# Softmax division moved from the probabilities to the head outputs, with the value products turned round

### What does this kernel compute?

```python
def _window_attention(q, k, v, kc, vc, sink):
    ...
    p = jax.nn.softmax(jnp.concatenate([s_loc, s_ctx, s_sink], axis=-1), axis=-1).astype(v.dtype)
    nk = 3 * A_BLOCK
    o = (jnp.einsum('bngrqk,bnkgd->bnqgrd', p[..., :nk], vw)
         + jnp.einsum('bngrqc,bcgd->bnqgrd', p[..., nk:nk + L], vc))
    return o.reshape(B, S, H * dh)
```

### What does the change do?

The exponentials are turned and multiplied with the values without being divided. In the value products the turned probabilities (128 x 128) are now the stationary operand and the values (64 columns) the moving one, so that the result has queries as rows. VectorE then divides a whole tile of 8 heads by its row sums in one operation, out of PSUM into the place of the queries (`qk`), and TensorE turns the result back in four transposes, after which ScalarE copies it to `oT` as before, two pairs later than before.

```diff
                     def probs_T(m):
                         i, c = PAIRS[l][m]
-                        pe.wait_ge(S["probs_scaled"], at("probs_scaled", m + 1))
+                        pe.wait_ge(S["probs"], at("probs", m + 1))
...
-                        for k in range(k0, NT):
-                            for side in range(2):
-                                v0 = HD * (side if br == 0 else 2 * c + side)
-                                last = nc.tensor.matmul(bank[i % 2][HD * side:HD * (side + 1), P * c:P * (c + 1)],
+                        for side in range(2):
+                            v0, h0 = HD * (side if br == 0 else 2 * c + side), P * c + HD * side
+                            for k in range(k0, NT):
+                                last = nc.tensor.matmul(bank[i % 2][:, h0:h0 + HD],
+                                                        a["PT"][:, m % 2, side, P * k:P * (k + 1)],
                                                         a["v"][:, k, v0:v0 + HD],
-                                                        a["PT"][:, m % 2, side, P * k:P * (k + 1)],
                                                         start=(k == k0), stop=(k == NT - 1))
                         if c == 3:
                             last.then_inc(S["heads_out"], 1)
+
+                    def heads_turn(i):
+                        pe.wait_ge(S["heads_scaled"], at("heads_scaled", i + 1))
+                        for c in range(4):
+                            last = nc.tensor.transpose(bank[i % 2][:, P * c:P * (c + 1)],
+                                                       a["qk"][:, i, P * c:P * (c + 1)], ident[:, :])
+                        last.then_inc(S["heads_turned"], 1)
...
                         probs_T(m)
                         if m >= 1:
                             values(m - 1)
+                        i, c = PAIRS[l][m]
+                        if c == 2 and i >= 1:
+                            heads_turn(i - 1)
                     values(nm - 1)
+                    heads_turn(nq - 1)
...
                     def out_copy(i):
-                        act.wait_ge(S["heads_out"], at("heads_out", i + 1))
+                        act.wait_ge(S["heads_turned"], at("heads_turned", i + 1))
...
-                        if c == 1 and i >= 1:
+                        if c == 3 and i >= 1:
                             out_copy(i - 1)
...
-                    def probs_scale(m):
-                        i, c = PAIRS[l][m]
-                        lo, n = 0 if i < LT else SEQ, 8 * i + 2 * c
-                        dve.wait_ge(S["probs"], at("probs", m + 1))
-                        link(v.reciprocal(a["rinv"][:, n:n + 2], a["rsum"][:, n:n + 2]))
-                        for side in range(2):
-                            sc = a["S"][:, m % NS, side, lo:512]
-                            last = v.tensor_scalar(sc, sc, a["rinv"][:, n + side:n + side + 1], None, ALU.mult)
-                        last.then_inc(S["probs_scaled"], 1)
+                    def heads_scale(i):
+
+                        heads = slice(8 * i, 8 * i + 8)
+                        dve.wait_ge(S["probs"], at("probs", 4 * i + 4))
+                        link(v.reciprocal(a["rinv"][:, heads], a["rsum"][:, heads]))
+                        dve.wait_ge(S["heads_out"], at("heads_out", i + 1))
+                        v.tensor_tensor(a["qk"][:, i, 0:512].rearrange("p (h d) -> p h d", d=HD),
+                                        bank[i % 2][:, :].rearrange("p (h d) -> p h d", d=HD),
+                                        a["rinv"][:, heads].unsqueeze(2).broadcast_to([P, 8, HD]), ALU.mult)\
+                            .then_inc(S["heads_scaled"], 1)
...
                         if m + 1 < nm:
                             score_max(m + 1)
-                        probs_scale(m)
+                        i, c = PAIRS[l][m]
+                        if c == 1 and i >= 1:
+                            heads_scale(i - 1)
+                    heads_scale(nq - 1)
```

More of the change, by code:

```diff
@@ L246, in signals @@
         return dict(bias_turned=nbias, bias_ready=nbias, prep_var=NT, prep_std=NT, prep_qk=NT, qk_T=NT + nq, qk_copied=NT + nq,
-                    scores=na, score_max=na, probs=na, probs_scaled=na, probs_T=na, probs_copied=na,
-                    heads_out=nq, heads_copied=nq)
+                    scores=na, score_max=na, probs=na, probs_T=na, probs_copied=na,
+                    heads_out=nq, heads_scaled=nq, heads_turned=nq, heads_copied=nq)
     if kind in ("gla0", "gla1"):
```

### What did one profiled run look like?

One profiled execution on the slowest core, in us unless ns is written; L12 is line 12 of the kernel. 1 busy time (PEld: TensorE's weight loads), 2 busy tenths in 40 slices (PEclk: granted clock), 3 DMA queues, 4 the chain that ended last, 5 costly groups with the idle time before them and its releaser, 6 DMA issues. The chain is left out here.

```text
span 3738.4 us, 28411 instructions
## 1 busy us (share of the span) xinstructions
PE 3090.4 (83%) x9458; PEld 1504.2 (40%) x9458; DVE 1916.9 (51%) x4302; ACT 801.3 (21%) x2176; POOL 1024.9 (27%) x938
## 2 busy tenths in 40 slices
PE   6989898999987777777777777799989987777776
PEld 4444554444442232232222222444558663232222
DVE  1474333111267667676766765355341257676654
ACT  2354332100211111111111111234231021111111
POOL 0011221000024444444444444110220004444443
PEclk8999999999999999999999999999999999999999
DMA  5113513221249999999999999522524429999997
GB/s 200 36 37 105 194 68 130 73 90 56 71 181 421 421 421 418 417 412 417 412 421 413 408 421 421 226 61 93 212 78 130 144 85 422 422 419 421 418 420 329
DMA packets 226888, 985.57 MB, mean 264 GB/s; under 512 B 18883, under 2 KB 71029, under 8 KB 128437
## 3 DMA queue, kind: packets, MB, share of 16 engines
q0 software_dynamic: 113792, 815.86, 53.0%
q1 hardware_dynamic: 110928, 167.26, 13.3%
q10 hardware_dynamic: 2020, 0.62, 0.1%
HBM read 982.64 MB, written 1.05 MB: 263 GB/s over the span
## 5 line engine op out<-in xcount | busy, mean ns | idle before, releaser
L1058 PE MATMUL banks<-ring,arena 128*128 128x512 f32 x1840 | 871.0, 618 | 286.7 <-ACT arena L1439 286.6
L1058 PE MATMUL banks<-arena 128*128 128x512 f32 x1232 | 585.8, 619 | 215.2 <-ACT arena L1439 215.2
L1928 DVE SCALAR_TENSOR_TENSOR arena<-ring,arena 128x1024 f32<-128x1024 f32 x460 | 559.5, 1225 | 359.8 <-DMA ring<-in_peer_uv,arena 355.9
L557 POOL DMA_INDIRECT ring<-in_peer_uv,arena x460 | 525.1, 1141 | 613.2 <-PE banks L1058 593.8
L557 POOL DMA_INDIRECT arena<-in_peer_uv,arena x308 | 350.3, 1137 | 1209.3 <-POOLq L623 778.6
L1058 PEld LDWEIGHTS banks<-ring,arena 128*128 128x128 f32 x1840 | 340.5, 194 | 815.4 <-ACT arena L1439 463.3
L1439 ACT ACTIVATE arena<-ident,arena 128x128 f32<-128x128 f32 x768 | 266.3, 394 | 1588.3 <-DVE arena L1935 1588.3
L706 PE MATMUL banks<-hT,ring 128*128 128x512 f32 (+1 forms) x1536 | 527.9, 498 | 2.9 <-ACTq L1451 2.9
L1928 DVE SCALAR_TENSOR_TENSOR arena<-arena 128x1024 f32<-128x1024 f32 x308 | 375.4, 1225 | 277.1 <-DMA arena<-in_peer_uv,arena 275.5
L1058 PEld LDWEIGHTS banks<-arena 128*128 128x128 f32 x1232 | 228.8, 195 | 567.7 <-ACT arena L1439 304.5
L706 PEld LDWEIGHTS banks<-hT,ring 128*128 128x128 f32 x1536 | 291.0, 191 | 218.4 <-issue 196.6
(11 more groups left out here) (233 smaller groups left out, 2590.3 us busy)
## 6 DMA issues: line engine op xcount, KB each, us to landing
ring<-in_w_mod SPq DMA_DIRECT2D x24, 2048.0 KB, 12.5
ring<-in_w_in SPq DMA_DIRECT2D x34, 1024.0 KB, 5.4
ring<-in_w_in SPq DMA_DIRECT2D x16, 2048.0 KB, 8.0
ring<-in_w_pq SPq DMA_DIRECT2D x8, 2048.0 KB, 7.9
ring<-in_w_oc SPq DMA_DIRECT2D x8, 1024.0 KB, 7.9
ring<-in_w_out SPq DMA_DIRECT2D x4, 2048.0 KB, 7.7
ring<-in_peer_uv,arena POOLq DMA_INDIRECT x460, 13.6
arena<-in_peer_uv,arena POOLq DMA_INDIRECT x308, 13.6
```

Of the source, the lines that this page charges most:

```text
L557: pool.indirect_dma_start(out=slots[k % R], out_offset=None, in_=table, in_offset=bass.IndirectOffsetOnAxis(ap=e["idx"][:, i, k % PK:k % P ...
L1058: last = nc.tensor.matmul(bank[i % 2 + 2 * c][:, :], e["diag"][:, g % DB, :], slots[k % R][:, D + 512 * c:D + 512 * (c + 1)], start=(k % P ...
L1928: v.scalar_tensor_tensor(out=e["junk"][:, g % 2, :], in0=slots[(g - first) % R][:, 0:D], scalar=1.0, in1=e["tok"][:, i, :], op0=ALU.mult, ...
```

### How long did it take before?

| what | value |
|---|---|
| time, median of 3 runs | 3743.22 us (3741.79 to 3745.89) |
| time of the profiled execution, its span | 3740.23 us, 3738.4 us |
| TensorE (matmuls), busy share of the span | 3090.4 us, 83% |
| VectorE, busy share | 1916.9 us, 51% |
| ScalarE, busy share | 801.3 us, 21% |
| VectorE, one latent pair of branch B: L1716, L1721, L1722, L1729, L1732 (two) | 0.68, 0.68, 1.22, 0.15, 0.88 us |
| step from one latent pair to the next, branch B (266.55 to 269.99 us) | 3.44 us |
| ScalarE, one latent pair: L1227 (two), its readings of the sum (two), L1234 | 0.71, 0.19, 1.01 us each |
| ScalarE, L1239, one tile | 0.59 us |
| turnings of L803 that waited for L1732 (matmul side) | 78 of 320, 74.5 us in all |

### Did it help?

The edit hardly moved the run time (+0.36%).

The changed kernel takes 3758.14 us (median of 7 runs, 3753.57 to 3762.10) against 3745.13 us for the kernel before in the same comparison (7 runs, 3741.79 to 3749.40). The ratio is 1.0036, 95% interval 1.0027 to 1.0045: slower by 13.0 us (10.1 to 16.9). The forecast was 3775 us, 3762 at the least, a loss of some 32 us: the direction came, the size did not.

What follows compares the result with a forecast made beforehand. The prediction took TensorE, at 4.36 us a latent pair, to bound the attention loops: +28 us latent pairs, +8 context pairs, +2 starts and ends, less some 3 each for first and last pairs, so 3743 + 32 = 3775 us, range 3762 to 3786.

Steps and rivals of the forecast that it cites:

- That TensorE would take over the pace, slower as the result: Attention loops: TensorE needs 4.36 us a latent pair, VectorE some 2.7; slower by over 0.2% given chance 0.88.
- The other way that had been named: Value products: stay at 1.02 us, TensorE 3.3 us a pair, about 3738 us; chance within 0.2% 0.07, faster 0.05.
- That the load of 128-column weights, not the 64 moving columns, sets the cost of a turned product: Value products: about 132 ns an instruction, so 16 take about 2.1 us a latent pair, 1.05 more.
- TensorE's latent step, forecast 4.36 us: Latent pairs: 3.18 + 1.05 (products) + 0.13 (transposes) = 4.36 us, 0.9 more than the step; 32 pairs, +28 us.
- Context pairs were forecast at +0.5 us: Context pairs: 8 instructions gain 0.55, transposes 0.13, against 0.17 to 0.19 of waiting; 16 pairs give +8 us.
- The loops' starts, forecast -1.1 us each: Start of each of four attention loops: loses 1.1 us of division.
- The ends: End of each of four loops: division, turning and handshakes add about 1.7 us; with the starts, +2 us in all.
- the forecast's parts for them: Loop middles and ends: latent +28, context +8 us, ends 1.7 each; some 3 off for late pairs with slack.

### Why the kernel became slower, and by less than forecast

**The main cause.** Before, VectorE set the pace of the attention loops (3.44 us a latent pair, with TensorE waiting 0.26 us for the division); the change relieved VectorE and loaded TensorE, which was only 0.33 us behind it. With the division left out of the old kernel altogether the step is 3.11 us and the kernel takes 3715.8 us instead of 3743.2. With the value products turned round in that kernel, and nothing else, the step is 3.82 us and the time is back at 3743.4 us: turning them costs 27.6 us, 22.6 of it in the loops, as much as the division had cost. The division by tiles and the turning back, read as the difference between the loops of the changed kernel and of that one, add 9.4 us more, 7.4 of them at the loops' ends. So the loops went from 173.9 to 183.0 us, and the kernel from 3745.1 to 3758.1 us.

**That TensorE would take over the pace, slower as the result: right.** After, TensorE's rows have no waits in the steady latent pairs, and VectorE waits 1.27 us a pair for scores. With the division put back pair by pair into the changed kernel the latent step stayed at 3.81 us, so VectorE had indeed dropped out of it. The other way that had been named, by which 64 moving columns would halve an instruction, leave the products at 1.02 us a pair and the kernel near 3738 us, did not come: they took 1.82 us.

**That the load of 128-column weights, not the 64 moving columns, sets the cost of a turned product: right as far as the width goes, but its price was oversized.** With the weights cut to 64 columns and all else kept, the products went from 114 to 67 ns an instruction and the kernel from 3758 to 3734 us. The forecast had 132 ns an instruction, and measured were 114 ns, 1.82 us a pair instead of 2.1. The 132 ns are the busy time of 96 instructions of another stage (L688, 128-column weights, 2 moving columns) divided by their number. That mean counts each group's last instruction beyond the start of the next group, and it takes in a group at the lower clock. Lines of the kernel before, timeline of TensorE's matmuls:

```profile
571.86 1.71 PE L688 MATMUL banks<-pick,mod_row 128*128 128x2 f32 x8
...
594.37 0.95 PE L688 MATMUL banks<-pick,mod_row 128*128 128x2 f32 x8
595.25 1.92 PE L679 MATMUL banks<-ring,c_col 128*32 128x512 f32 x16
```

The first group ran at a granted clock of 0.50, the second at 1.00. From start to start the second takes 0.88/8 = 110 ns, and the next one, from 597.88 to 598.80 us, 115 ns, so the old kernel's own rows, read in this way, held a price of 110 to 115 ns. That 2 and 64 moving columns cost alike with 128-column weights, and that halving the width took away 47 ns, shows the width as the price; that it is spent in the load is argued from that. The Trainium skill, page "TensorE: Matmul & The Clock Gate", section "LDWEIGHTS (loading the stationary operand)", gives a load as its columns divided by 1.2 in ns, whatever the depth. By that rule an estimate would be 107 ns for 128 columns and 53 ns for 64; the measured spacings of 114 and 67 ns are 7 and 14 ns longer: the direction agrees, and the narrow ones gain less than the rule gives.

**TensorE's latent step, forecast 4.36 us: this was the first step that failed.** Measured are 3.82 us, and 0.44 us for each tile's turning back, 0.11 a pair: 3.93 us. Of the 0.43 us too much, 0.28 is the pace of the products (2.1 against 1.82). The step grew by 0.49 us and not by 0.9, which over 32 pairs makes some 16 us in place of the forecast 28. Two small pieces lay between groups. The scores had been read as 1.12 us beside a wait, and take 1.06 us where none follows. The turning of the probabilities ahead of the products took 1.02 us where products with 64-column weights followed and 0.93 us where those with 128-column weights did. On such a boundary the Trainium skill, page "TensorEngine Tiling (Array Packing)", section "Key Properties", says that a change of tiling mode drains TensorE; the 0.09 us would fit that, but no run here separates it from other causes. Context pairs were forecast at +0.5 us, 8 us over 16 of them; their step went from 2.05 to 2.06 us, plus 0.11 for the turning, because the wait for the division, 0.17 to 0.19 us, was there to be used up: some 2 us in all.

**The loops' starts, forecast -1.1 us each: the second step that failed.** They gained 2.3 us in each loop of layer 0 and 3.1 to 3.3 us in layer 1, 11.0 us in all, not 4.4. Only the division's own 1.03 us had been counted. Two things were left out. First, before, the first division queued on VectorE behind the scaling and maxima of the second pair, and TensorE's first turning waited 2.31 us for it in branch B; after, it starts right behind the exponentials, 0.42 us after TensorE had become idle. This brings the first turning 1.9 to 2.0 us nearer to the first scores in each loop, 7.7 us in all: an order on one engine, not only a duration, went off the path. The other 3.3 us lie between the first turning and the first value products, 0.3 and 0.4 us in layer 0, 1.2 and 1.5 in layer 1. There, second, stood a spell of the lower clock behind the old waits: in layer 1 the granted clock was 0.50 for the 5.8 us from the first turning on in both loops before, and after it was 0.54 for 3.7 us in branch A and 1.00 in branch B. How much of the 3.3 us is the clock was not separated, as at full clock TensorE waited there for ScalarE's copy instead (1.29 us in branch B, layer 0).

**The ends** became 1.4 to 2.9 us longer, 8.1 us in all. With the products turned but no division and no turning back the ends were only 0.7 us longer than before; the other 7.4 us come with the division of the last tile, its turning back and the copy, each waiting for the one before. That the steps of the middle (+12.0) and the ends together gave +20.1, where the forecast's parts for them come to some +36, and the starts -11.0 instead of -4.4, is how +32 became +9 in the loops. That the direction was right rests on the mechanism; that the time came within 4 us of the range is in part luck: the steady steps and the starts came out cheaper than forecast, and the ends, with some +4 us in the forecast's terms for them, dearer.

**What stays open.** The medians differ by 13.0 us, 10.1 to 16.9 by the interval, and the loops account for 9.1. Between the profiled executions the rest is +4.2 us. In it are two spells of TensorE at its lower clock, at the two stages that follow branch B. The tables of stretches give the granted clock: 0.57 between 304 and 308 us and 0.50 between 2592.9 and 2597 us (half speed, 1.2 of 2.4 GHz), where the kernel before has 1.00. The first products there, 16 instructions of L852, took 3.52 and 3.64 us instead of 1.92:

```profile
304.00:308.00 4.00, 3.75 (x17) 0.89 (x18) 0.08 (x2) 0.26 (x2) 2.17 (x4) 0.57 0.54 159
...
2592.90:2597.00 4.10, 4.02 (x17) 1.05 (x18) 0.08 (x2) 0.26 (x1) 2.16 (x4) 0.50 0.59 183
```

(Columns: stretch; length; busy time of TensorE's matmuls, its weight loads, VectorE, ScalarE and GpSimd with their counts; granted clock; share and GB/s of the DMA.) In the rows ahead of both TensorE was idle for 0.85 us (waiting for the last division) and 0.71 us (stages meeting). But with the division put back in its place, and with the narrow weights, the same end of branch B in layer 0 was followed by 1.92 us, so the longer end does not bring the spell each time; these two had it at the stage behind branch A of layer 0 instead, where 64 instructions took 29.39 and 29.43 us in place of 27.73. Moreover, outside the loops the profiled spans differ among the kernels of this study by up to 10 us: 3564.5 us before, 3568.7 with the change, 3563.8 without division, 3568.0 with that and turned products, 3570.4 with the division put back, 3574.3 with narrow weights. One execution of each was profiled. The long stretch between the loops of the two layers took 2172.8 us before and 2175.5 with the change, but also 2175.7 with the old products and no division, so that part of the difference needs no turned products. Whether the remaining 4 us belong to the change was not settled.

### What carries over to other kernels?

Before taking work off the engine that sets a loop's pace, read how far behind the next engine is from start to start: here it was 0.33 us a pair, and a change that relieves one by 1.0 us and loads the other by 0.7 lengthens the steady step. Take the price of an instruction from start to start, in rows at the clock that your loop will have: a mean over busy times gave 132 ns here where such a reading gave 110 to 115. Choose a product's stationary operand with its load in mind: with 64 moving columns the width of the weights was the price (114 ns for 128, 67 ns for 64), and the narrow operand was better placed there. And price the start and the end of a short loop by the order of the work on each engine: in four loops of 8 to 16 pairs they moved by -11.0 and +8.1 us, against +12.0 us in the middles.

### What did the runs show of the hardware?

- A float32 product of this kind appears as two load and matmul instructions. With 64 moving columns they went at 114 ns each for 128-column weights and 67 ns for 64-column weights.
- In the old form, 64-column weights with 128 moving columns, two heads in two halves of the array, went at 64 ns each. In other stages 512 moving columns over the whole array took 0.43 us an instruction, so 128 at that rate would take some 107 ns: an estimate, by which the old form profited both from narrow weights and from the two halves working side by side. No run separated the two. The Trainium skill, page "TensorEngine Tiling (Array Packing)", section "Key Properties", says that tiles can load weights and multiply in parallel; the 64 ns against the estimated 107 fit that.
- The same turning of probabilities, 8 instructions, took 1.02 or 0.93 us from its start to the next group's, by what followed it.
- The clock fell at the starts of these short loops: in the kernel before, behind idle times of 1.85 and 2.31 us of TensorE, the granted clock was 0.50 for 5.8 us in branch B of layer 1, and the four score instructions there took 2.08 us instead of 1.13.
